# Reciprocal of the softmax row sums on VectorE instead of logarithm and exponential on ScalarE, in the prompt part of a forgetting-attention layer

## The chip, the cores and the metric

One core of a Trainium2 chip runs the whole program. The metric is the device time of one execution in microseconds, as the median of several runs. The engines are TensorE (PE for matmuls, PEld for its weight loads), VectorE (DVE), ScalarE (ACT), GpSimd (POOL) and SyncE (SP, which here only issues transfers). Each engine works off its own queue in order, and engines wait for each other through semaphores.

## The reference

The reference is one inference step of a trunk of two layers, for a prompt of 1024 tokens and 8 x 8 sample tokens. The first layer mixes forgetting attention with RWKV-7 heads, the second is a gated DeltaNet; each is followed by a gated feed-forward with a short convolution. The change touches the attention of the prompt alone: 8 heads of width 64, one batch, with a decay from the forget gates added to the scores.

```python
def fox_attend_prompt(q, k, v, logf):
    Fk = jnp.cumsum(logf, axis=1).transpose(0, 2, 1)
    def one_block(args):
        s = jnp.einsum('bqhd,bkhd->bhqk', qi, k, preferred_element_type=F32) * scale
        s = s + Fq[..., :, None] - Fk[..., None, :]
        s = jnp.where(kpos[None, :] <= qpos[:, None], s, -jnp.inf)
        p = jax.nn.softmax(s, axis=-1)
        return jnp.einsum('bhqk,bkhd->bqhd', p.astype(v.dtype), v)
...
o_a = o.reshape(B, T, FOX_W) * jax.nn.sigmoid(og)
```

## The kernel before, in words

The program is a chain of phases, each with its own block of code for every engine, and a phase begins when the one before it has ended on all engines. `fox_heads` (line 1236) is the phase of the prompt's attention. It runs once.

After a prologue (gates, decays, transposes for the first head) the phase runs a loop over heads h = -1 to 7 and steps s = 0 to 11, written out on every engine in the same order. A head has two groups of 512 queries, G = 0 (steps 0 to 3, four tiles of 128 keys) and G = 1 (steps 4 to 11, eight tiles). `group_of` gives group, key tile and first valid column of a step. Of a key tile on the diagonal only 512, 384, 256 or 128 columns are computed.

In a step the engines do this:

- TensorE makes a row-wise score product of the next head (`score`, lines 1521 to 1523, in eight of the twelve steps), which serves to find row maxima; the turned score product of this head's step (`score_turned`, lines 1535 to 1538, into one of two banks ST); and the value products of the step two before (`value`, lines 1552 to 1554, the lag is `LAG = 2`). Transposes of the next heads' queries, keys and maxima go through one more bank, PP.
- ScalarE takes the exponential of the turned scores twice, once in full precision into `pr` (line 1698) and once rounded into `phi` (line 1701), and copies transposed queries, keys and maxima out of PP (lines 1627 to 1645).
- VectorE reduces the row maxima (line 1740), makes the low part `plo = pr - phi` (line 1757), the low parts of queries and keys (line 1735), and arranges the maxima (lines 1750 and 1751).
- GpSimd normalizes coming rows (`root`, `norm`, `gain_keys`).

The value products of a group accumulate in one bank, O, of 128 partitions by 512 columns. The value operand has 64 columns of values and 64 of ones, so one half of O's partitions holds the numerators (`own_rows`) and the other half the row sums, 64 times over (`sums`). There is one bank O for all groups: the first value product of the next group overwrites it.

When the last value product of a group has been issued (semaphore `summed`), three things happen. In `invert` (lines 1648 to 1657) ScalarE writes the logarithm of the sums into `rb` and raises `logd`, then the exponential of minus that and raises `inverted`. In `gated` (lines 1760 to 1764) VectorE multiplies the numerators by the output gate held in `foxT` and raises `muled`. In `finish` (lines 1444 to 1452) GpSimd multiplies `foxT` by `rb` and raises `finished`. `value` waits in steps 0 and 4, ahead of the first value product of a group, until `logd` and `muled` are both there for the group before. The trace names `rb` by the buffer it lies in, trunk_xT, and O by fh_O.

Places in the order: `invert` of a group G = 0 stands at the beginning of step 6 of its head, ahead of that step's exponentials, and that of G = 1 at step 2 of the next head. `gated` stands in the same steps, behind that step's maximum and the low part of the step before. TensorE's first value product of the next group is issued in the same steps too, behind the step's score products. `finish` stands one step later. After the last head all three come once more.

Of the kernel before, what the change touches and what calls it, by code (L numbers as in the profile page):

```python
# [24 lines left out]
ACT = mybir.ActivationFunctionType  # L25
# [13 lines left out]
H, DH = 8, 64  # L39
# [1196 lines left out]
def fox_heads(nc, C, p, q_gain, k_gain, b_f, spare, sog_in, v_in, foxT, sgs, qTs, kTs, lfs, fk, fv, flf, page_table, table,  # L1236
# [35 lines left out]
    with Phase(nc, "fh") as ph:  # L1272
# [17 lines left out]
        rb = V[:, SEQ + RING * W:SEQ + (RING + 2) * W].rearrange("p (r w) -> p r w", r=2)  # L1290
# [7 lines left out]
        O, PP = ph.ps("O", [P, 512]), ph.ps("PP", [P, 512])  # L1298
# [1 line left out]
        frow_in = [ph.sem(f"frow_in{b}") for b in range(RING)]  # L1300
        (gains_in, gcol_in, fv_out, sgs_in, fl_in, zeroed, z_made, nabbed, logged, lf_done, lf_out, squared, meaned, rooted,
         normed, ko_done, ko_out, pp_done, act_out, dve_out, opened, v_high, v_low, ones_set, frow_out, scored,
         maxed, z_set, wide, expd, high, low, summed, logd, muled, inverted, finished, masked, e_made, dve_step, act_step,
         pool_step) = (ph.sem(s) for s in (
             "gains_in", "gcol_in", "fv_out", "sgs_in", "fl_in", "zeroed", "z_made", "nabbed", "logged", "lf_done", "lf_out",
             "squared", "meaned", "rooted", "normed", "ko_done", "ko_out", "pp_done", "act_out", "dve_out", "opened",
             "v_high", "v_low", "ones_set", "frow_out", "scored", "maxed", "z_set", "wide", "expd", "high",
             "low", "summed", "logd", "muled", "inverted", "finished", "masked", "e_made", "dve_step", "act_step",
             "pool_step"))
        block = ph.block()  # L1310

        def group_of(s):

            G, kt = (0, s) if s < 4 else (1, s - 4)
            return G, kt, max(0, kt - 4 * G) * P

        def lanes(h):

            own_rows = slice(h % 2 * DH, h % 2 * DH + DH)
            return own_rows, slice(DH - h % 2 * DH, 2 * DH - h % 2 * DH)  # L1320
# [151 lines left out]
        def _(pe):  # L1472
# [68 lines left out]
            def value(g):  # L1541
                h, s = divmod(g, 12)
                G, kt, o = group_of(s)
                n = 2 * h + G
                if s in (0, 4):
                    pe.wait_ge(logd, n)
                    pe.wait_ge(muled, n)
                pe.wait_ge(low, g + 1)
                at, b, last = kt * PAIRS + h // 2, h % 2, s in (3, 11)
                w1 = v1[:, at, b:b + 2, :].rearrange("p a d -> p (a d)")  # L1550
                w0 = v0[:, at, b:b + 2, :].rearrange("p a d -> p (a d)")
                pe.matmul(O[:, o:], w1, phi[:, g % RING, o:], start=(kt == 0), stop=False)
                pe.matmul(O[:, o:], w1, plo[:, g % RING, o:], start=False, stop=False)
                pe.matmul(O[:, o:], w0, phi[:, g % RING, o:], start=False, stop=last).then_inc(summed, 1)
# [20 lines left out]
            for h in range(-1, H):  # L1575
                for s in range(12):
                    if h + 1 < H and s in UNIT:
                        score(h + 1, UNIT[s])
                    g = 12 * h + s
                    if h >= 0:  # L1580
                        score_turned(h, s)
                    if g >= LAG:
                        if g == LAG:
                            pe.wait_ge(v_low, 2)
                        value(g - LAG)
                    if s in (0, 3) and h + 2 < H:
                        turn("q", h + 2, s // 3)
                    if s in (5, 9) and h + 2 < H:
                        turn("k", h + 2, (s - 5) // 4)
                    if s in (0, 5) and h + 2 == H:  # L1590
                        turn_samples(s // 5)
                    if s == 1 and h >= 0:
                        turn_maxima(h, 1)
                    if s == 7 and h + 1 < H:
                        turn_maxima(h + 1, 0)
            for g in range(12 * H - LAG, 12 * H):
                value(g)

        @block.scalar
        def _(act):  # L1600
# [6 lines left out]
            def square(j, x):  # L1607
                src, dst = part(j, x)
                act.wait_ge(rows_in[j % 2][x], 16 * (j // 2 + 1))
                if j >= 2:  # L1610
                    act.wait_ge(meaned, 2 * (j - 1) + x + 1)
                act.activation(dst, src, ACT.Square).then_inc(squared, 1)
# [7 lines left out]
            def high_rows(kind, h, half):  # L1620

                r, cols = h % RING, slice(half * W, (half + 1) * W)
                act.wait_ge(pp_done, place[kind, h, half] + 1)
                if kind == "q" and half == 0 and h >= RING:
                    act.wait_ge(wide, (h - RING + 1) * 12)
                if kind == "q":
                    act.activation(A[:DH, r, cols], PP[:DH], ACT.Copy, scale=gcol[:DH, 0:1]).then_inc(e_made, 1)
                    src, dst = A[:DH, r, cols], Q2[:DH, r, cols]
                else:
                    act.activation(B[:DH, r, cols], PP[:DH], ACT.Copy, scale=gcol[:DH, 1:2]).then_inc(e_made, 1)  # L1630
                    src, dst = B[:DH, r, cols], B[DH:, r, cols]
                act.wait_ge(e_made, 4 * h + 2 * "qk".index(kind) + half + 1)
                act.copy(dst, src).then_inc(act_out, 1)

            def samples(x):
                act.wait_ge(pp_done, place["s", x, 0] + 1)
                for q in range(2):
                    ins = act.activation((qTs, kTs)[x][q * DH:(q + 1) * DH],
                                         PP[:DH, q * PAIRS * NS:(q + 1) * PAIRS * NS].rearrange("p (m t) -> p m t", t=NS),
                                         ACT.Copy, scale=gcol[:DH, x:x + 1])  # L1640
                ins.then_inc(act_out, 1)

            def maxima(h, G):
                act.wait_ge(pp_done, place["z", h, G] + 1)
                act.copy(Q2[E0:E0 + 4, h % RING, G * W:(G + 1) * W], PP[E0:E0 + 4]).then_inc(z_set, 1)
                act.sem_inc(act_out, 1)

            def invert(h, G):

                own_rows, sums = lanes(h)  # L1650
                n = 2 * h + G
                act.wait_ge(summed, 12 * h + (12 if G else 4))
                if n >= 2:
                    act.wait_ge(finished, n - 1)
                act.activation(rb[own_rows, G], O[sums], ACT.Ln).then_inc(logd, 1)
                act.wait_ge(logd, n + 1)
                act.activation(rb[own_rows, G], rb[own_rows, G], ACT.Exp, scale=-1.0).then_inc(inverted, 1)
            act.wait_ge(sog_in, 16)
            for half in range(2):
                act.activation(sog[:, 4 * half:4 * half + 4, :], sog[:, 4 * half:4 * half + 4, :], ACT.Sigmoid)\  # L1660
# [25 lines left out]
            for h in range(-1, H):  # L1686
                for s in range(12):
                    g = 12 * h + s
                    if s == 2 and h > 0:
                        invert(h - 1, 1)  # L1690
                    if s == 6 and h >= 0:
                        invert(h, 0)
                    if h >= 0:
                        _, _, o = group_of(s)
                        act.wait_ge(wide, g + 1)
                        if g >= RING:
                            act.wait_ge(low, g - RING + 1)
                        act.activation(pr[:, g % RING, o:], ST[g % 2][:, o:], ACT.Exp).then_inc(expd, 1)
                        if g >= RING:
                            act.wait_ge(summed, g - RING + 1)  # L1700
                        act.activation(phi[:, g % RING, o:], ST[g % 2][:, o:], ACT.Exp).then_inc(high, 1)
                    if s in (0, 3) and h + 2 < H:
                        high_rows("q", h + 2, s // 3)
                    if s in (5, 9) and h + 2 < H:
                        high_rows("k", h + 2, (s - 5) // 4)
                    if s in (0, 5) and h + 2 == H:
                        samples(s // 5)
                    if s == 1 and h >= 0:
                        maxima(h, 1)
                    if s == 7 and h + 1 < H:  # L1710
                        maxima(h + 1, 0)
                    if s in (2, 7) and h % 2 == 0 and h < 6:
                        square(h // 2 + 2, s // 7)
            invert(H - 1, 1)

        @block.vector
        def _(dve):
# [40 lines left out]
                    .then_inc(low, 1)  # L1758

            def gated(h, G):  # L1760
                own_rows, _ = lanes(h)
                dve.wait_ge(summed, 12 * h + (12 if G else 4))
                o = foxT[own_rows, h // 2, G * W:(G + 1) * W]
                dve.tensor_tensor(o, O[own_rows], o, ALU.mult).then_inc(muled, 1)
            dve.memset(gcol[DH:, :], 1.0)
# [18 lines left out]
            sums = PP[:, :NT * H].rearrange("p (t h) -> p t h", h=H)  # L1784
# [16 lines left out]
            for h in range(-1, H):  # L1801
                for s in range(12):
# [15 lines left out]
                    if s in (4, 9) and h % 2 == 0 and h < 6:  # L1818
                        mean(h // 2 + 2, int(s == 9))
            low_part(12 * H - 1)  # L1820
            gated(H - 1, 1)


# [2759 lines left out]
```

## Time and profile before

| what | value |
|---|---|
| median of 3 runs | 4213.0 us (4205.28 to 4213.45) |
| profiled execution | 4209.58 us, span 4208.0 us |
| granted TensorE clock over the span | 0.918 |
| instructions | 64508 |
| stage of the change | about 1045 to 1280 us of the span |

The profile is of one execution. Busy time is given for each engine; lines of the form L1655 are lines of the kernel. "Idle before" is the time the engine stood still directly ahead of an instruction, with what ended the wait. The granted clock is a share of 2.4 GHz, so 0.50 is 1.2 GHz. The timeline gives the start and the duration of single instructions in microseconds from the start of the span.

### The profile page before, as it was taken

What the parts mean: (1) busy time and instruction counts of PE and PEld (TensorE: products, weight loads), DVE (VectorE), ACT (ScalarE), POOL (GpSimd) and SP (SyncE); (2) the same over time, 40 slices, a digit from 0 to 9 for tenths busy, and PEclk for the clock granted to TensorE, in tenths of its full rate; (3) what the DMA queues carried; (4) which work ended last, traced back from release to release, by engine and by line L of the source; (5) the groups of instructions that cost most, each with busy time, mean ns of one, the idle gap of its engine ahead of it and who ended that gap; (6) DMA issues with size and microseconds to landing.
All of it is one profiled execution on the core that took longest, in us unless ns stands there. A gap on an engine that the chain in (4) does not pass through costs nothing. (4 is left out here: it accounts for less than half of the span.)

```text
span 4208.0 us, 64508 instructions
## 1 busy us (share of the span) xinstructions
PE 3700.9 (88%) x23773; PEld 3511.9 (83%) x23773; DVE 2318.0 (55%) x4107; ACT 1034.3 (25%) x1911; POOL 1301.8 (31%) x1034
## 2 busy tenths in 40 slices
PE   8999488865778989999998899867877999999996
PEld 8999277753656889999998899757876999999996
DVE  3155677634553256656555665237864366555654
ACT  2000233215774221111111222014541111111113
POOL 4221333323213333333323233215543233232321
PEclk9999689966898999999999999878997999999998
DMA  5244311022007411011111122222332111111101
GB/s 182 78 150 144 106 46 45 8 64 75 17 11 260 148 42 61 30 54 35 55 35 31 52 89 86 83 69 67 86 77 76 40 51 55 35 50 40 50 30 52
DMA packets 372301, 290.81 MB, mean 69 GB/s; under 512 B 100815, under 2 KB 338703, under 8 KB 371781
## 3 DMA queue, kind: packets, MB, share of 16 engines
q1 hardware_dynamic: 322072, 214.51, 17.6%
q10 hardware_dynamic: 44940, 57.32, 4.0%
q0 software_dynamic: 5120, 16.78, 1.1%
q8 instruction: 99, 1.62, 0.2%
q14 instruction: 70, 0.57, 0.0%
HBM read 216.46 MB, written 74.06 MB: 69 GB/s over the span
## 5 line engine op out<-in xcount | busy, mean ns | idle before, releaser
L1037 PE MATMUL fup_acc<-ffn_high,w_wh 128*128 128x364 f32 (+1 forms) x2112 | 700.9, 332 | 19.7 <-DVE ffn_low L1157 15.0
L1038 PE MATMUL fup_acc<-ffn_low,w_wh 128*128 128x364 f32 (+1 forms) x2112 | 699.1, 331 | 0.0
L1039 PE MATMUL fup_acc<-ffn_high,w_wl 128*128 128x364 f32 (+1 forms) x2112 | 698.8, 331 | 0.0
L1213 DVE TENSOR_TENSOR trunk_xT<-fup_dn,trunk_xT 128x364 f32<-128x364 f32 x528 | 282.7, 535 | 256.7 <-PE fup_dn L1069 256.7
L1037 PEld LDWEIGHTS fup_acc<-ffn_high,w_wh 128*128 128x128 f32 x2112 | 401.3, 190 | 23.4 <-issue 9.4
L1038 PEld LDWEIGHTS fup_acc<-ffn_low,w_wh 128*128 128x128 f32 x2112 | 401.5, 190 | 0.0
L1039 PEld LDWEIGHTS fup_acc<-ffn_high,w_wl 128*128 128x128 f32 x2112 | 401.2, 190 | 0.0
L1067 PE MATMUL fup_dn<-fup_gh,fup_dh 128*128 128x364 f32 (+1 forms) x1056 | 346.8, 328 | 0.0
L1068 PE MATMUL fup_dn<-fup_gl,fup_dh 128*128 128x364 f32 (+1 forms) x1056 | 346.2, 328 | 0.0
L1069 PE MATMUL fup_dn<-fup_gh,fup_dl 128*128 128x364 f32 (+1 forms) x1056 | 345.8, 327 | 0.0
L354 PE MATMUL p_acc<-p_wh,even_in_high 128*128 128x296 f32 (+1 forms) x936 | 281.9, 301 | 9.0 <-DVE even_in_low L393 6.4
L355 PE MATMUL p_acc<-p_wl,even_in_high 128*128 128x296 f32 (+1 forms) x936 | 282.2, 301 | 0.0
L356 PE MATMUL p_acc<-p_wh,even_in_low 128*128 128x296 f32 (+1 forms) x936 | 281.0, 300 | 0.0
L954 POOL TENSOR_TENSOR w_wl<-w_ws,w_wh 128x1024 fp32r<-128x1024 f32 x108 | 259.6, 2403 | 8.7
L1121 ACT ACTIVATE fup_conv<-fup_hp,fup_cur 128x1024 f32<-128x1024 f32 x88 | 109.6, 1245 | 577.0 <-DVE fup_hs L1188 577.0
L971 POOL COPY fup_cur<-ffn_taps 128x4 f32 (+1 forms) x88 | 16.5, 188 | 709.3 <-DVE fup_conv L1202 709.3
L1201 DVE SCALAR_TENSOR_TENSOR fup_conv<-fup_hp,fup_cur,fup_conv 128x1024 f32<-128x1024 f32 x176 | 225.3, 1280 | 3.1
L952 POOL CAST w_wh<-w_ws 128x1024 fp32r<-128x1024 f32 x108 | 126.9, 1175 | 318.0 <-PE fup_acc L1039 258.2
L1185 DVE TENSOR_TENSOR fup_hp<-fup_acc,fup_rs 128x364 f32<-128x364 f32 (+1 forms) x264 | 125.4, 505 | 158.0 <-PE fup_acc L1039 146.7
L1068 PEld LDWEIGHTS fup_dn<-fup_gl,fup_dh 128*128 128x128 f32 x1056 | 198.6, 188 | 0.0
L1067 PEld LDWEIGHTS fup_dn<-fup_gh,fup_dh 128*128 128x128 f32 x1056 | 198.2, 188 | 0.1
L1069 PEld LDWEIGHTS fup_dn<-fup_gh,fup_dl 128*128 128x128 f32 x1056 | 198.1, 188 | 0.0
(778 smaller groups left out, 8626.9 us busy)
## 6 DMA issues: line engine op xcount, KB each, us to landing
w_ws<-in_ffn_w_up SPq DMA_DIRECT2D x88, 512.0 KB, 3.8
fup_ds<-in_ffn_w_down SPq DMA_DIRECT2D x22, 1024.0 KB, 5.7
fs_kp<-in_cache_fox_k SPq DMA_DIRECT2D x64, 256.0 KB, 5.4
fs_vp<-in_cache_fox_v POOLq DMA_DIRECT2D x64, 256.0 KB, 5.3
ev<-p_o ACTq DMA_DIRECT2D x104, 148.0 KB, 1.8
p_ws<-in_ev_w_in SPq DMA_DIRECT2D x12, 1184.0 KB, 6.8
qkv<-gqkv_conv ACTq DMA_DIRECT2D x24, 544.0 KB, 2.7
w_ws<-in_od_w_in SPq DMA_DIRECT2D x24, 512.0 KB, 4.1
```

The costliest lines, as they stand in the source:

```text
L354: pe.matmul(ps, xh[:, k, cols], wh[:, b, k], start=(k == 0), stop=False)
L355: pe.matmul(ps, xh[:, k, cols], wl[:, b, k], start=False, stop=False)
L356: mm = pe.matmul(ps, xl[:, k, cols], wh[:, b, k], start=False, stop=(k == KD - 1))
L954: pool.tensor_tensor(wl[:, b], ws[:, b], wh[:, b], ALU.subtract).then_inc(low, 1)
L1037: pe.matmul(ps, wh[:, b, k], xh[:, k, c0:c0 + w_], start=(k == 0), stop=False)
L1038: pe.matmul(ps, wh[:, b, k], xl[:, k, c0:c0 + w_], start=False, stop=False)
L1039: mm = pe.matmul(ps, wl[:, b, k], xh[:, k, c0:c0 + w_], start=False, stop=(k == KD - 1))
L1067: pe.matmul(ps, dh[:, s, cols], gh[:, s, c0:c0 + w_], start=(s == 0), stop=False)
L1068: pe.matmul(ps, dh[:, s, cols], gl[:, s, c0:c0 + w_], start=False, stop=False)
L1069: mm = pe.matmul(ps, dl[:, s, cols], gh[:, s, c0:c0 + w_], start=False, stop=(s == 1))
L1201: dve.scalar_tensor_tensor(cp, hp[:, b, j:j + SEQ], cur[:, b, j:j + 1], cp, ALU.mult, ALU.add)
L1213: dve.tensor_tensor(xT[:, t, c0:c0 + w_], dn[m % 2][:, :w_], xT[:, t, c0:c0 + w_], ALU.add).then_inc(added, 1)
```

## The change

ScalarE's `invert` and the semaphore `logd` are taken out, with the three places that called it. VectorE's `gated` now takes the reciprocal of the row sums, straight from the accumulator bank into `rb`, ahead of the gating product, and raises `inverted` for it. With the reciprocal goes the wait that `invert` had, for the product on GpSimd that last read that part of `rb`. TensorE's first value product of a group waits for `inverted` in place of `logd`.

```diff
@@ value, on TensorE
                 if s in (0, 4):
-                    pe.wait_ge(logd, n)
+                    pe.wait_ge(inverted, n)
                     pe.wait_ge(muled, n)
@@ on ScalarE
-            def invert(h, G):
-
-                own_rows, sums = lanes(h)
-                n = 2 * h + G
-                act.wait_ge(summed, 12 * h + (12 if G else 4))
-                if n >= 2:
-                    act.wait_ge(finished, n - 1)
-                act.activation(rb[own_rows, G], O[sums], ACT.Ln).then_inc(logd, 1)
-                act.wait_ge(logd, n + 1)
-                act.activation(rb[own_rows, G], rb[own_rows, G], ACT.Exp, scale=-1.0).then_inc(inverted, 1)
...
-                    if s == 2 and h > 0:
-                        invert(h - 1, 1)
-                    if s == 6 and h >= 0:
-                        invert(h, 0)
...
-            invert(H - 1, 1)
@@ gated, on VectorE
             def gated(h, G):
-                own_rows, _ = lanes(h)
+                own_rows, sums = lanes(h)
                 dve.wait_ge(summed, 12 * h + (12 if G else 4))
+                if 2 * h + G >= 2:
+                    dve.wait_ge(finished, 2 * h + G - 1)
+                dve.reciprocal(rb[own_rows, G], O[sums]).then_inc(inverted, 1)
                 o = foxT[own_rows, h // 2, G * W:(G + 1) * W]
                 dve.tensor_tensor(o, O[own_rows], o, ALU.mult).then_inc(muled, 1)
```

## Rows read from the trace of the kernel before

**Rows 1.** The page's busy time, share and instructions of each engine, whole span.
```profile
PE 3700.9 (88%) x23773; PEld 3511.9 (83%) x23773; DVE 2318.0 (55%) x4107; ACT 1034.3 (25%) x1911; POOL 1301.8 (31%) x1034
```

**Rows 2.** Busy time by window, attention stage: PE, PEld, DVE, ACT, POOL, clock, DMA.
```profile
1045.00:1280.00 235.00, 181.18 (x888) 136.84 (x886) 134.29 (x221) 180.20 (x315) 52.80 (x31) 0.86 0.07 15
```

**Rows 3.** TensorE's waits in the stage: total us, times, longest.
```profile
PE fh_O L1552 <- ACT trunk_xT L1655: 26.8, 13, 2.8
PE fh_O L1552 <- DVE fh_plo L1757: 15.3, 13, 2.5
PE fh_O L1552 <- DVE even_mix_foxT L1764: 5.0, 2, 2.6
```

**Rows 4.** Groups by line in the stage, ScalarE and VectorE: count, busy us, mean ns.
```profile
L1764 DVE TENSOR_TENSOR even_mix_foxT<-fh_O,even_mix_foxT 64x512 f32<-64x512 f32 x16 | 11.0, 685 | 0.9 <-PE fh_O L1554 0.6
...
L1655 ACT ACT_TABLE_LOAD x16 | 20.5, 1283 | 0.3
L1657 ACT ACT_TABLE_LOAD x16 | 20.5, 1283 | 0.3
L1657 ACT ACTIVATE trunk_xT<-trunk_xT 64x512 f32<-64x512 f32 x16 | 10.1, 629 | 0.2
L1655 ACT ACTIVATE trunk_xT<-fh_O 64x512 f32<-64x512 f32 x16 | 9.5, 592 | 0.2
```

**Rows 5.** Reciprocals of other stages, by source line: minimum/median/maximum in ns.
```profile
L2115 DVE RECIPROCAL fs_ri<-fs_rs x8: 164/164/165, 1305.2 to 1392.3; 128x1 f32<-128x1 f32 x8
L4052 DVE RECIPROCAL gd_rm<-gd_mk x32: 165/166/167, 2806.3 to 3066.4; 128x2 f32<-128x2 f32 x32
L3453 DVE RECIPROCAL odd_gdn_beta<-gg_eb x1: 602/602/602, 2790.4 to 2790.4; 128x72 f32<-128x72 f32 x1
```

**Rows 6.** Timeline, first and seventh boundary A: start us, duration us, instruction.
```profile
1049.62 0.59 ACT L1655 ACTIVATE trunk_xT<-fh_O 64x512 f32<-64x512 f32 x1
1049.87 0.68 DVE L1764 TENSOR_TENSOR even_mix_foxT<-fh_O,even_mix_foxT 64x512 f32<-64x512 f32 x1
1050.65 0.77 PE L1552 MATMUL fh_O<-fh_phi,fh_v 128*128 128x512 f32 x1 [2.40 <-DVE even_mix_foxT L1764]
...
1239.79 0.68 DVE L1764 TENSOR_TENSOR even_mix_foxT<-fh_O,even_mix_foxT 64x512 f32<-64x512 f32 x1
1240.57 0.47 PE L1552 MATMUL fh_O<-fh_phi,fh_v 128*128 128x512 f32 x1 [1.76 <-ACT trunk_xT L1655]
```

**Rows 7.** Timeline, first boundary B and the last head's boundary A.
```profile
1071.15 0.68 DVE L1764 TENSOR_TENSOR even_mix_foxT<-fh_O,even_mix_foxT 64x512 f32<-64x512 f32 x1
1072.32 0.50 PE L1552 MATMUL fh_O<-fh_phi,fh_v 128*128 128x512 f32 x1 [1.78 <-ACT trunk_xT L1655]
...
1264.66 0.69 DVE L1764 TENSOR_TENSOR even_mix_foxT<-fh_O,even_mix_foxT 64x512 f32<-64x512 f32 x1
1265.78 0.80 PE L1552 MATMUL fh_O<-fh_phi,fh_v 128*128 128x512 f32 x1 [1.58 <-ACT trunk_xT L1655]
```

**Rows 8.** Timeline, boundary B into the last head, and the stage's end.
```profile
1255.29 0.68 DVE L1764 TENSOR_TENSOR even_mix_foxT<-fh_O,even_mix_foxT 64x512 f32<-64x512 f32 x1
1257.28 0.50 PE L1552 MATMUL fh_O<-fh_phi,fh_v 128*128 128x512 f32 x1 [2.53 <-ACT trunk_xT L1655]
...
1275.93 0.69 DVE L1764 TENSOR_TENSOR even_mix_foxT<-fh_O,even_mix_foxT 64x512 f32<-64x512 f32 x1 [0.64 <-PE fh_O L1554]
1278.87 1.26 POOL L1452 TENSOR_TENSOR even_mix_foxT<-even_mix_foxT,trunk_xT 64x512 f32<-64x512 f32 x1 [9.84 <-ACT trunk_xT L1657]
```

**Rows 9.** Timeline, TensorE's low-part waits in the steps after a boundary B.
```profile
1079.88 0.33 PE L1552 MATMUL fh_O<-fh_phi,fh_v 128*128 128x128 f32 x1 [0.75 <-DVE fh_plo L1757]
...
1235.25 0.39 PE L1552 MATMUL fh_O<-fh_phi,fh_v 128*128 128x256 f32 x1 [0.25 <-DVE fh_plo L1757]
```

**Rows 10.** Busy time by window, after the first boundary A and the fifth boundary B.
```profile
1050.00:1056.00 6.00, 5.35 (x15) 4.17 (x16) 1.24 (x2) 4.88 (x9) 1.87 (x2) 0.50 0.00 0
1202.00:1208.00 6.00, 4.66 (x29) 3.31 (x27) 5.02 (x8) 5.34 (x12) 2.28 (x2) 1.00 0.01 1
```

More of the change, by code:

```diff
@@ L1302, in fox_heads @@
          normed, ko_done, ko_out, pp_done, act_out, dve_out, opened, v_high, v_low, ones_set, frow_out, scored,
-         maxed, z_set, wide, expd, high, low, summed, logd, muled, inverted, finished, masked, e_made, dve_step, act_step,
+         maxed, z_set, wide, expd, high, low, summed, muled, inverted, finished, masked, e_made, dve_step, act_step,
          pool_step) = (ph.sem(s) for s in (
@@ L1307, in fox_heads @@
              "v_high", "v_low", "ones_set", "frow_out", "scored", "maxed", "z_set", "wide", "expd", "high",
-             "low", "summed", "logd", "muled", "inverted", "finished", "masked", "e_made", "dve_step", "act_step",
+             "low", "summed", "muled", "inverted", "finished", "masked", "e_made", "dve_step", "act_step",
              "pool_step"))
```

## The prediction

> **What bounds the kernel now.** The page's totals come first [rows 1]: over the whole span TensorE is busy 88% of the time, ScalarE 25%, VectorE 55%. That average says nothing of this change, since all that it touches runs in one stage, the prompt part of attention, once in the program, from about 1045 to 1280 us. So the second view is the busy times of that stage alone [rows 2]: in 235 us TensorE is busy 181.2, ScalarE 180.2, VectorE 134.3, GpSimd 52.8, and the mean granted clock is 0.86. Two engines stand at 77%. Which of them sets the pace is told by the third view, what TensorE waited for in the stage [rows 3]: 26.8 us on ScalarE's logarithm (line 1655) in 13 waits, 5.0 us on VectorE's gating product (line 1764) in 2, and 15.3 us on the low part of the weights (line 1757). The reader is to see that all of the first two lie at one kind of place, the first value product of a group (line 1552), which may overwrite the accumulator bank O only when the old row sums and the old numerators have been read from it. There are 16 groups (8 heads, two halves); I call the end of a half G=0 a boundary A (step 6 of the head) and of G=1 a boundary B (step 2 of the next head). Between boundaries TensorE has work queued nearly throughout, so a boundary that frees the bank later moves everything behind it, and one that frees it earlier brings it forward.
>
> **What is removed.** Sixteen times on ScalarE: a table load, the logarithm, a table load, the exponential [rows 4]: 1.283 + 0.592 + 1.283 + 0.629 = 3.79 us, in all 60.6 us of its busy time. Only the first half of that, 1.283 + 0.592 = 1.88 us to the end of the logarithm, stands on TensorE's path; the second half keeps ScalarE from the next step's exponentials and GpSimd from its product (line 1452), but TensorE has score and value products of earlier steps meanwhile.
>
> **What is added.** Sixteen reciprocals on VectorE, 64 x 512, in front of the gating product. The stage has no reciprocal; the nearest rows are of other stages [rows 5]: 164 ns for one column, 166 ns for two, 602 ns for 72. Between 1 and 72 columns that is (602 - 164) / 71 = 6.17 ns a column, more than four times what the gating product takes: 685 ns for 512 columns, 1.34 ns a column even if nothing of it is fixed [rows 4]. At 512 columns I get 164 + 511 x 6.17 = 3.32 us. The bounds: from below the 0.685 us of the gating product itself, which reads the same bank with the same shape; from above the 72-column row in strict proportion, 602 x 512 / 72 = 4.28 us. I take 3.32, as the only long reciprocal in the trace is on that line and neighbouring VectorE work gives me no reason for proportion.
>
> The Trainium skill (VectorE: DVE Perf Modes, First, the fixed hardware budget) says that a reciprocal runs as an iterated divide with a repeat count of 8. Read as eight cycles an element at the 0.96 GHz of that page, this is an estimate of 4.27 us for 512 columns, with which the sum below would end near 4276. The row of 72 columns gives 6.17 ns and not 8.3, so by the trace the page's count is not the price; but it speaks against a cheap reciprocal.
>
> **What that does at a boundary A** [rows 6]. In the first head VectorE ends its low part and starts the gating product at 1049.87, ScalarE's logarithm starts at 1049.62, and TensorE goes on at 1050.65: the two readers come out level, and here the gating product is even the last. Now the reciprocal starts where the product did, the product follows, and TensorE goes on about 0.10 us after the product's end (1050.65 less 1049.87 and 0.685): 3.32 + 0.685 + 0.10 = 4.11 us after the old start of the product instead of 0.78. VectorE does not come to that place sooner for ScalarE being free: just ahead in its queue stand the maximum of a score product that TensorE makes in the same step, and the low part behind it. So a boundary costs 4.11 - 0.78 = 3.33 us. There are seven A boundaries of heads 1 to 7 with TensorE resuming 0.77 to 0.80 us after the product's start (first and last shown), in all 23.3 us.
>
> **At a boundary B** [rows 7]. VectorE is earlier here, since ScalarE copies the row maxima first: product at 1071.15, TensorE on at 1072.32, 1.17 us later. Six B boundaries and the last head's A have 1.04 to 1.23 (first and last shown), mean 1.14: 7 x (4.11 - 1.14) = 20.8 us. The last head's start [rows 8] has the product at 1255.29 and TensorE at 1257.28: 4.11 - 1.99 = 2.1 us. The end of the stage, also [rows 8], waits for no matmul: product at 1275.93, GpSimd's last product at 1278.87 after the exponential; now it starts at 1275.93 + 3.32 + 0.685 + 0.08 = 1280.0, 1.2 us later. Sum at the boundaries: 23.3 + 20.8 + 2.1 + 1.2 = 47.4 us.
>
> **What comes back.** While VectorE works on the reciprocal, ScalarE makes the next exponentials, so the first low part follows the product at once. That helps only where TensorE waits for a low part within a few steps after a boundary B; five such waits, from 0.75 us to 0.25 us (first and last shown), hold 3.4 us [rows 9]. The other low-part waits, some 12 us of the 15.3, come, but for one, in step 11 behind VectorE work that follows TensorE's own transposes, so they move along. I take back 3 us, at most 8 if part of the second kind goes too.
>
> **The clock.** In the stage the granted clock was 0.86 on the mean [rows 2], so 235 x 0.14 x 2 = 66 us ran at 1.2 GHz instead of 2.4. These stretches follow TensorE's idle time at boundaries: it is 0.50 after the first boundary A and 1.00 after the fifth boundary B [rows 10]; read through stretch by stretch, it fell at 12 of 15 boundaries, and the three without a fall are B boundaries with under 1.9 us of idle. With 4.7 to 6 us of idle at each I expect a fall at all 15: 66 x 3 / 12 = 16 us more at half speed, of which half is lost, 8; some of it passes in the idle time itself. I take 6 us, between 0 and 16 (all fifteen as long as the longest single one, 6.7 us: (100 - 66) / 2).
>
> **The new wait and the queues.** VectorE now waits for GpSimd's product of the group before last (finished) ahead of the reciprocal. That product ends a full half head, some 12 us or more, before, so the wait costs nothing; were it late, the low parts and maxima behind it would stand, and TensorE with them. Behind the 3.32 us on VectorE stand the maximum and low part of the next step. Their customers are TensorE's next scores and values, which are themselves held at the bank, so nothing is added to the boundary's price. GpSimd gets its product 1 to 2 us later than now in most groups; nothing waits for it but the store-back and the wait just named. No DMA is moved. Work after the stage moves as a whole.
>
> **The sum.** 47.4 - 3 + 6 = 50.4 us. The profiled execution took 4209.6 us (span 4208.0 and 1.6 around it), which gives 4260.0; the median of the runs shown is 4213.0, 3.4 above, which would give 4263. I forecast 4261 us.
>
> **The rivals.** (1) The reciprocal costs its upper bound, 4.28 us: 16 x 0.96 = 15 us more, 4276. For it: only one long reciprocal exists to fit a line to. Against: the short ones fix the line's start at 164 ns.
> (2) The low-part waits go too, because ScalarE has 60 us less to do: 12 us less than the forecast, 4249. Against: ScalarE was idle, waiting for TensorE, ahead of most of them.
> (3) Not slower: the reciprocal streams a column at the pace of the product, 0.685 us. Then TensorE goes on 0.685 + 0.685 + 0.10 = 1.47 us after the old product start: 0.69 later at seven A, 0.33 later at seven, 0.5 earlier once, 1.5 earlier at the end: 5 us, less 3 that comes back, with no longer idle for the clock: 4212, no measurable change. It decides from a reciprocal of about 1.0 us downward: 47.4 - 3 = 44.4 us falls to 8 when each of the 16 is 2.3 us shorter than 3.32. Against it: 72 columns alone take 0.60 us.
> (4) Faster: a reciprocal as in (3), and ScalarE's exponentials, now 1.9 us earlier after each boundary, shorten the 15.3 us of low-part waits by most of it: 4200. It needs both.
> That ScalarE keeps loading tables is no rival: the logarithm is the only function in the loop that brought loads [rows 4].
>
> **How the numbers follow.** Forecast (boundaries priced by the line, with its clock bounds) 0.70, (1) 0.14, (2) 0.08, (3) 0.05, (4) 0.03. A measurement of this kernel can tell about 0.2%, 8 us, from no change. Slower by more than that: 0.70 + 0.14 + 0.08 = 0.92; within it 0.05; faster 0.03. The range: below, the forecast with 8 us taken back and the clock at 0, 47.4 - 8 = 39 on 4209.6: 4249, less 2 for the spread of the runs: 4247; above, rival (1) with a little more of the clock: 4280.
>
> **What would show it.** Right: sixteen reciprocals of about 3.3 us; no table load in the loop, ScalarE some 60 us less busy; TensorE's waits at line 1552 all on the gating product, sixteen less one of 4.5 to 6 us, together near 78 us where it was 31.8; the stage some 50 us longer and the rest of equal length. Wrong: a reciprocal near 0.7 us; VectorE reaching the reciprocal earlier than the product started before, in steps counted from TensorE's resuming; low-part waits vanishing.

## The result and the profile after

The changed kernel takes 4268.9 us (median of 4 runs, 4264.1 to 4277.6), the kernel before 4211.5 us in the runs beside it: some 57 us more. The ratio estimated from the runs is 1.0146, 95% interval 1.0128 to 1.0163; the quotient of the two medians is 1.0136, inside that interval. The profiled execution has a span of 4264.5 us against 4208.0.

The change does what it says. First the page's busy time of the changed kernel, then the groups by line on VectorE in the stage (count, busy us, mean ns, idle before; this view ends at 1340 us, before the sixteenth gating product).

```profile
PE 3715.7 (87%) x23773; PEld 3528.8 (83%) x23773; DVE 2356.6 (55%) x4123; ACT 975.3 (23%) x1847; POOL 1302.2 (31%) x1034
```

```profile
L1749 DVE RECIPROCAL trunk_xT<-fh_O 64x512 f32<-64x512 f32 x16 | 53.7, 3356 | 1.1 <-PE fh_O L1554 0.6
...
L1751 DVE TENSOR_TENSOR even_mix_foxT<-fh_O,even_mix_foxT 64x512 f32<-64x512 f32 x15 | 10.3, 689 | 0.5
```

ScalarE is 59.0 us less busy than in [rows 1], with 64 instructions fewer, and no table load is left in the stage; the reciprocals take 3.356 us each. Now what TensorE waited for in the stage (total us, times, longest), which answers to [rows 3].

```profile
PE fh_O L1552 <- DVE trunk_xT L1749: 63.0, 12, 6.1
PE fh_O L1552 <- DVE even_mix_foxT L1751: 16.8, 3, 6.0
PE fh_O L1552 <- DVE fh_plo L1741: 12.8, 10, 2.5
```

The two waits at the bank hold 79.8 us where they held 31.8, so 48.0 us are there; the low-part waits went down by 2.5. The profile names the reciprocal for 12 of the 15 waits at the bank, but the timeline has TensorE going on 0.10 us after the end of the gating product at all 15: the product that stands behind the reciprocal is still the last to end. To see the whole, the next views take the stage of each kernel from the loop's first value product to the end of GpSimd's last product: start and end, length, busy time of PE, PEld, DVE, ACT and POOL with counts, granted clock, DMA share, GB/s. The kernel before, then the changed one.

```profile
1040.50:1280.13 239.63, 185.68 (x917) 140.66 (x915) 137.47 (x228) 183.88 (x323) 52.92 (x31) 0.86 0.07 15
```

```profile
1043.10:1342.29 299.19, 199.49 (x916) 153.26 (x915) 183.57 (x244) 124.56 (x258) 54.73 (x31) 0.78 0.06 12
```

The stage is 59.6 us longer, the rest of the program 3.1 us shorter. In those 59.6 us TensorE is idle 45.8 us more (239.63 - 185.68 = 53.95 before, 99.70 after) and busy 13.8 us more, with the same matmuls: at a clock of 0.78 on the mean instead of 0.86, 299.2 x 0.22 x 2 = 132 us of the stage ran at 1.2 GHz instead of 67. So the loss has two parts, some 46 us of standing and some 14 us of slower matmuls.

One boundary in the timeline, the first A, answers to [rows 6]; the busy time by window after the fifth B to [rows 10].

```profile
1051.82 0.68 DVE L1741 TENSOR_TENSOR fh_plo<-trunk_xT,fh_phi 128x512 fp32r<-128x512 f32 x1
1052.53 3.36 DVE L1749 RECIPROCAL trunk_xT<-fh_O 64x512 f32<-64x512 f32 x1
1055.92 0.68 DVE L1751 TENSOR_TENSOR even_mix_foxT<-fh_O,even_mix_foxT 64x512 f32<-64x512 f32 x1
1056.70 0.76 PE L1552 MATMUL fh_O<-fh_phi,fh_v 128*128 128x512 f32 x1 [5.92 <-DVE even_mix_foxT L1751]
```

```profile
1240.00:1246.00 6.00, 5.80 (x19) 4.58 (x20) 1.47 (x5) 1.12 (x3) 2.27 (x2) 0.50 0.01 3
```

The reciprocal starts right behind the low part, where the product stood, and TensorE resumes 4.17 us after its start; at the other 14 boundaries it is 4.17 to 4.18. After the fifth B, where the kernel before kept the full clock, TensorE now runs at half.

### The profile page after: what moved, and what is told of

The parts are those of the page before. It is cut to its first block and busy times, and to the rows that moved or that the text cites. A ratio compares the mean times of both kernels' runs of the same rounds, so it can differ in the third digit from the quotient of the medians.

```text
span 4264.5 us, 64460 instructions
## 1 busy us (share of the span) xinstructions
PE 3715.7 (87%) x23773; PEld 3528.8 (83%) x23773; DVE 2356.6 (55%) x4123; ACT 975.3 (23%) x1847; POOL 1302.2 (31%) x1034
## 5 line engine op out<-in xcount | busy, mean ns | idle before, releaser
L1037 PE MATMUL fup_acc<-ffn_high,w_wh 128*128 128x364 f32 (+1 forms) x2112 | 700.5, 332 | 19.2 <-DVE ffn_low L1157 14.5
```

The costliest lines, as they stand in the source:

```text
L1037: pe.matmul(ps, wh[:, b, k], xh[:, k, c0:c0 + w_], start=(k == 0), stop=False)
```

## The experiments

The theory after the result: the price is the time for which VectorE holds the accumulator bank against TensorE, plus the clock that TensorE loses by standing. Against it stood these rivals: the cost is in the hand-over and not in the length of the reciprocal; it is the 54 us of added VectorE work, wherever it stands; the clock is a bystander; ScalarE's relief hides a further loss, or a gain. All times are medians, all ratios against the kernel before in the same comparison; they are estimated from its runs and can lie up to 0.0011 from the quotient of the medians.

| kernel | us | ratio to before, 95% | stage us | TensorE idle us | busy us | clock |
|---|---|---|---|---|---|---|
| before | 4208.0 to 4211.5 | | 239.6 | 54.0 | 185.7 | 0.86 |
| changed | 4268.9 | 1.0146 (1.0128 to 1.0163) | 299.2 | 99.7 | 199.5 | 0.78 |
| reciprocal of 256 columns | 4240.8 | 1.0067 (1.0051 to 1.0084) | 267.3 | 74.9 | 192.4 | 0.82 |
| reciprocal of 64 columns | 4210.9 | 1.0001 (0.9990 to 1.0011) | 235.7 | 56.7 | 179.0 | 0.89 |
| ScalarE kept at its old work | 4265.6 | 1.0132 (1.0113 to 1.0151) | 299.1 | 99.7 | 199.4 | 0.78 |
| changed, TensorE filled | 4238.5 | 1.0056 (1.0038 to 1.0074) | 262.6 | 39.8 | 222.9 | 0.98 |
| before, TensorE filled | 4198.3 | 0.9979 (0.9969 to 0.9989) | 232.8 | 32.3 | 200.5 | 0.91 |
| sums copied out | 4211.5 | 1.0005 (0.9994 to 1.0015) | 245.5 | 59.1 | 186.4 | 0.85 |
| copied early | 4206.4 | 0.9989 (0.9977 to 1.0000) | 233.9 | 50.2 | 183.7 | 0.87 |
| copied early, reciprocal late | 4221.0 | 1.0031 (1.0022 to 1.0041) | 251.8 | 60.6 | 191.2 | 0.83 |
| one reciprocal for two heads | 4188.8 | 0.9946 (0.9930 to 0.9963) | 214.7 | 41.1 | 173.5 | 0.92 |
| logarithm for two heads, ScalarE | 4200.2 | 0.9975 (0.9965 to 0.9985) | 228.1 | 52.2 | 175.9 | 0.89 |

Stage, busy time and clock are the windows of one profile each, idle is length less busy. Three of the profiled executions lie off their medians: 4245.0 us for the changed kernel filled, 4190.5 for the kernel before filled, and 4199.5 for one reciprocal for two heads.

**The length of the reciprocal.** Two kernels shorten it, leave out the inverse of the other columns, and change nothing else (the first is shown, the second has 64 in place of 256):

```diff
-                dve.reciprocal(rb[own_rows, G], O[sums]).then_inc(inverted, 1)
+                dve.reciprocal(rb[own_rows, G, :256], O[sums, :256]).then_inc(inverted, 1)
```

> The reciprocal covers 256 of the 512 columns; the inverse of the other half of each group's queries is left out. By the line through the trace's reciprocals it takes 164 ns + 255 x 6.2 ns = 1.75 us instead of 3.36. Theory (the reciprocal holds the accumulator bank against TensorE): each of 15 boundaries and the end is 1.6 us shorter, 26 us in all, and up to 8 us more if TensorE's clock falls for a shorter time: 4235 to 4243 us where the changed kernel has 4269. Rival (the cost is in the order of the waits, in the hand-over between engines, not in the length of the reciprocal): no change, 4265 to 4273.

> The reciprocal covers 64 of the 512 columns; the inverse for the other 448 queries of a group is left out. By the line of the trace it takes 0.56 us. Theory (length of the bank hold): 16 x 2.8 us = 45 us less than the changed kernel at the boundaries, and the clock falls no longer than in the kernel before: 4210 to 4222 us, so that ScalarE's 60 us less are worth nothing that can be measured. Rival (ScalarE's relief is a gain that the long reciprocal hides): 4190 to 4205.

The reciprocals by source line (minimum/median/maximum in ns), of 256 and of 64 columns:

```profile
L1749 DVE RECIPROCAL trunk_xT<-fh_O x16: 1750/1755/1760, 1052.2 to 1306.1; 64x256 f32<-64x256 f32 x16
```

```profile
L1749 DVE RECIPROCAL trunk_xT<-fh_O x16: 550/555/560, 1054.3 to 1277.8; 64x64 f32<-64x64 f32 x16
```

With 3.356 for 512 columns that is (3356 - 1755) / 256 = 6.25 ns a column and the same between 64 and 256, a straight line, so length is the dose. The kernel's time answers: 4210.9, 4240.8, 4268.9 us at 0.555, 1.755, 3.356 us. TensorE's idle time in the stage goes 56.7, 74.9, 99.7, that is 18.2 us for 16 x 1.2 = 19.2 us and 24.8 for 16 x 1.6 = 25.6: nearly one to one. The hand-over rival is out. At 64 columns the changed kernel is level with the kernel before. TensorE's waits at the bank are still longer there, 27.6 + 10.7 = 38.3 us against 31.8:

```profile
PE fh_O L1552 <- DVE trunk_xT L1749: 27.6, 11, 3.3
PE fh_O L1552 <- DVE fh_plo L1741: 13.1, 11, 2.5
PE fh_O L1552 <- DVE even_mix_foxT L1751: 10.7, 4, 3.1
```

So some 6.5 us of waiting are made up for elsewhere: the low-part waits are 2.2 us shorter, and TensorE is busy 6.7 us less at its clock of 0.89. Whether a freed ScalarE has a part in that was not tested at this length; the next run tests it at 512 columns.

**ScalarE's relief by itself.** The changed kernel, with the old logarithm and exponential put back on a tile that nobody reads (the main lines):

```diff
+                act.wait_ge(summed, 12 * h + (12 if G else 4))
+                act.wait_ge(act_step, n + 5)
+                act.activation(spent[own_rows], spent[own_rows], ACT.Ln).then_inc(logd, 1)
+                act.wait_ge(logd, n + 1)
+                act.activation(spent[own_rows], spent[own_rows], ACT.Exp, scale=-1.0).then_inc(act_step, 1)
```

> The changed kernel, with ScalarE made to do its old work for nobody: at the old places it waits for the last value product and takes a logarithm and an exponential of a tile of its own, with the four table loads' time as before; no engine waits for them. Theory (ScalarE stands idle at the boundary anyway while VectorE holds the bank): no change against the changed kernel, 4262 to 4275 us. Rival (freeing ScalarE gave part of the loss back): 4277 to 4295.

4265.6 us against 4268.9: not slower, and the intervals of the two ratios overlap (1.0113 to 1.0151 and 1.0128 to 1.0163). Its stage by window shows ScalarE at 185.4 us where the changed kernel has 124.6, and TensorE at the same idle time; TensorE's waits for the low part are the same too:

```profile
1040.20:1339.25 299.05, 199.37 (x916) 153.15 (x915) 185.45 (x244) 185.37 (x323) 54.14 (x31) 0.78 0.06 12
```

```profile
PE fh_O L1553 <- DVE fh_plo L1759: 12.8, 10, 2.5
```

So the 61 us taken off ScalarE are worth nothing here, where VectorE holds the bank for 4 us at a time.

**VectorE's work, or its place.** ScalarE copies the sums out of the bank, TensorE waits for the copy and the product, and the reciprocal follows the product, from the copy (against the changed kernel, shortened; the reciprocal ahead of the product goes):

```diff
 # TensorE, value
-                    pe.wait_ge(inverted, n)
+                    pe.wait_ge(copied, n)
 # ScalarE, at the old places of invert
+                act.copy(rb[own_rows, G], O[sums]).then_inc(copied, 1)
 # VectorE, behind gated
+                dve.wait_ge(copied, 2 * h + G + 1)
+                dve.reciprocal(rb[own_rows, G], rb[own_rows, G]).then_inc(inverted, 1)
```

> ScalarE copies the row sums out of the bank in the place where the logarithm stood (no table load), TensorE waits for the copy and the gating product, and VectorE takes the reciprocal from that copy, behind the product, in the same step. VectorE's work is that of the changed kernel. Theory (bank hold): TensorE's waits at the first value product go back to 25 to 32 us, clock as before: 4200 to 4213 us. Rival (54 us more of VectorE work delays low parts and maxima wherever it stands): 4240 to 4265.

4211.5 us, level with the kernel before, while VectorE does as much as in the changed kernel. Its stage by window, and TensorE's waits:

```profile
1045.00:1290.50 245.50, 186.38 (x917) 140.31 (x915) 191.56 (x244) 134.12 (x275) 55.22 (x31) 0.85 0.07 14
```

```profile
PE fh_O L1552 <- DVE fh_plo L1755: 26.9, 23, 3.0
PE fh_O L1552 <- issue: 13.6, 8, 2.5
...
PE fh_O L1552 <- DVE even_mix_foxT L1762: 6.1, 3, 2.4
PE fh_O L1552 <- ACT trunk_xT L1655: 5.7, 4, 1.5
```

VectorE's busy time is 191.6 us against 183.6, and the waits at the bank are back at 13.6 + 6.1 + 5.7 = 25.4 us, with those that the profile gives no releaser for; all eight of these stand at the first value product of a group. So it is the place and not the work that cost 57 us. The work is not free: low-part waits are 26.9 us instead of 12.8. ScalarE is also some 50 us less busy than in the kernel before; whether that hides a part of this cost was not tested.

**The clock.** TensorE makes score products that nobody reads ahead of its wait, 18 in the changed kernel (shown) and 7 in the kernel before:

```diff
                 if s in (0, 4):
+                    if n:
+                        pe.wait_ge(high, g + LAG)
+                        for _ in range(18):
+                            pe.matmul(ST[(g + LAG + 1) % 2][:], B[:, h % RING, :P], A[:, h % RING, :W], start=True, stop=True)
                     pe.wait_ge(inverted, n)
```

> The changed kernel, but at 15 group boundaries TensorE makes 18 score products of 512 columns that nobody reads (about 3.9 us at full clock) ahead of its wait for the bank, in place of standing still. Nothing is left out. Theory (some 14 us of the 57 are matmuls at half clock after the longer idle times): the stretches at 1.2 GHz, about 128 us of the stage, shrink to under 50 us, and the time falls by 15 to 40 us, to 4229 to 4254, although TensorE has 58 us more of work. Rival (the clock is a bystander; the waits alone make the time): no gain, 4265 to 4285.

> The kernel before, with 7 score products of 512 columns that nobody reads (1.5 us at full clock) ahead of TensorE's wait for the logarithm at 15 boundaries. Theory (the kernel before too runs about 65 us of this stage at 1.2 GHz because TensorE stands still 1.8 to 2.6 us at a time): fewer falls of the clock, 8 to 25 us less than the kernel before: 4185 to 4203 us. Rival (idle times of this length do not set the clock): 4208 to 4216.

Stage of the changed kernel filled, then of the kernel before filled:

```profile
1052.40:1315.03 262.63, 222.88 (x1186) 173.11 (x1185) 185.01 (x244) 123.89 (x259) 54.94 (x31) 0.98 0.06 14
```

```profile
1035.80:1268.59 232.79, 200.52 (x1022) 152.94 (x1020) 139.10 (x228) 183.05 (x323) 53.10 (x31) 0.91 0.07 15
```

The filled kernel makes 270 matmuls more and is 30.4 us faster than the changed kernel: its clock is 0.98 and 10 us of its stage ran at 1.2 GHz instead of 132. Its 270 fillers take 65.1 us of TensorE's 222.9, so all its other matmuls take 157.8 us where the changed kernel needs 199.5. This shows that the clock is a cause and not a bystander, and that it costs more than the 13.8 us by which it differs between the two kernels, since the kernel before pays for it too: filled, it is 0.9979 of itself, about 9 us. The reciprocal stands ahead of the bank's release as before in the filled kernel, and it stays slower than the kernel before.

**Freeing the bank early.** The copy and the product one step earlier, where the last value product has just been issued (VectorE's part, against the kernel that copies the sums out; ScalarE's copy moves in the same way):

```diff
-                    if s == 2 and h > 0:
+                    if s == 1 and h > 0:
                         gated(h - 1, 1)
-                    if s == 6 and h >= 0:
+                    if s == 5 and h >= 0:
                         gated(h, 0)
+                    if s == 2 and h > 0:
+                        inverse(h - 1, 1)
+                    if s == 6 and h >= 0:
+                        inverse(h, 0)
```

> As the kernel that copies the sums out, but the copy on ScalarE and the gating product on VectorE stand one step earlier (steps 5 and 1), where the last value product has just been issued; the reciprocal stays in steps 6 and 2. Theory (TensorE's idle time at the boundaries and the clock that falls after it are the stage's loss, in the kernel before too): waits at the boundaries under 8 us, fewer stretches at 1.2 GHz, 4160 to 4195 us, below both kernels; VectorE at some 188 us of work then is near the stage's length. Rival (the boundary wait only hides work that is late anyway): 4200 to 4215, the waits turning up at the low part.

4206.4 us, within the rival's range and not the theory's. TensorE's waits show why, and the timeline of one boundary B (VectorE and GpSimd, then TensorE's late value product):

```profile
PE fh_O L1552 <- DVE fh_plo L1755: 39.2, 31, 3.9
...
PE fh_O L1552 <- issue: 1.3, 4, 0.4
...
PE fh_O L1552 <- ACT trunk_xT L1655: 1.0, 1, 1.0
PE fh_O L1552 <- DVE even_mix_foxT L1762: 1.0, 2, 0.7
```

```profile
1138.25 3.34 DVE L1767 RECIPROCAL trunk_xT<-trunk_xT 64x512 f32<-64x512 f32 x1
1141.51 0.62 DVE L1738 TENSOR_REDUCE fh_mx<-fh_S 128x1 f32<-128x512 f32 x1
1141.66 1.26 POOL L1452 TENSOR_TENSOR even_mix_foxT<-even_mix_foxT,trunk_xT 64x512 f32<-64x512 f32 x1 [9.11 <-DVE trunk_xT L1767]
1142.16 2.64 DVE L1748 CAST fh_Z<-fh_mx 128x4 fp32r<-128x4 f32 x1
1142.88 1.89 POOL L1426 TENSOR_TENSOR trunk_xT<-trunk_xT,fh_rstd 128x1024 f32<-128x1024 f32 x1
1144.84 0.17 DVE L1749 TENSOR_TENSOR fh_Z<-fh_mx,fh_Z 128x4 fp32r<-128x4 f32 x1
1144.92 0.42 DVE L1755 TENSOR_TENSOR fh_plo<-trunk_xT,fh_phi 128x256 fp32r<-128x256 f32 x1
...
1145.40 0.58 PE L1552 MATMUL fh_O<-fh_phi,fh_v 128*128 128x256 f32 x1 [3.91 <-DVE fh_plo L1755]
```

The boundary waits are all but gone, 3.3 us are left of 32, and waits turn up again at the low parts: 39.2 us. The boundary shown has one of the two longest, and the reciprocal is only the smaller part of it. TensorE begins to wait at 1141.49 and the reciprocal ends at 1141.59; then come the maximum and a cast of 2.64 us, which takes 0.17 in the changed kernel:

```profile
L1734 DVE CAST fh_Z<-fh_mx 128x4 fp32r<-128x4 f32 x14 | 2.4, 172 | 0.5
```

The long cast lies over two operations of GpSimd, of which the first is the product that the reciprocal has just let go, and ends with the second. Taken over the stage, 17 operations of VectorE take over 0.25 us longer than the shortest of their line and shape, and all 17 lie over an operation of GpSimd. That lengthening makes up 11.0 of the 39.2 us (1.1 of 15.3 in the kernel before, 0.9 of 12.8 in the changed one), while TensorE's low-part waits overlap the reciprocals themselves for 3.9 us. So it is not shown that the 54 us in VectorE's queue make the low parts late by their length; what the reciprocal sets off on GpSimd has a part. No run takes GpSimd's work away, and like operations overlap it without being longer, so this cause is argued and not shown.

**Where the reciprocal stands.** The same kernel with the reciprocals two steps down VectorE's queue, in steps 4 and 8:

> The kernel with the early copy and the early product, its 16 reciprocals moved two steps down VectorE's queue (to steps 8 and 4). Theory (VectorE's queue holds 54 us of reciprocals wherever they stand; only their number or length helps): 4198 to 4210 us, low-part waits 33 to 45 us. Rival (the place in the queue is what makes the low parts late): low-part waits near 20 us, 4185 to 4195.

4221.0 us, more than either side expected. TensorE's waits:

```profile
PE fh_O L1552 <- DVE fh_plo L1755: 33.0, 26, 3.1
PE fh_O L1552 <- DVE even_mix_foxT L1762: 19.3, 8, 3.8
```

The place does matter, in the other direction: in step 4 the reciprocal stands ahead of the product of step 5, and the wait at the bank is back, 19.3 us in 8 waits, one at each A; the first head, with no reciprocal in its step 4, has the one of 0.28 us.

**Half the reciprocals.** Its cost goes by columns, and a head fills only 64 partitions. The copied sums of an even head wait for the odd head's; one reciprocal and one product on GpSimd serve both, in every second place (VectorE's part, against the kernel with the early copy):

```diff
+                if h % 2 == 0:
+                    return
                 dve.wait_ge(copied, 2 * h + G + 1)
-                dve.reciprocal(rb[own_rows, G], rb[own_rows, G]).then_inc(inverted, 1)
+                dve.reciprocal(rb[:, G], rb[:, G]).then_inc(inverted, 1)
```

> As the kernel with the early copy and the early product, but one reciprocal for two heads: the copied sums of an even head wait for those of the odd head, whose rows fill the other 64 partitions, and one reciprocal of 128 x 512 and one product of GpSimd serve both. VectorE does 8 reciprocals of 3.36 us instead of 16. Theory (what kept the early copy from gaining was the 54 us of reciprocals in VectorE's queue ahead of the low parts): low-part waits fall from 39 us to 20 to 28, time 4180 to 4198 us. Rival (the low parts are late for the product's new place): waits stay near 39, 4200 to 4210.

In the other kernel ScalarE inverts the pair, in steps 4 and 8, with logarithm and exponential:

> Early copy and early product, and the inverse of the copied sums by ScalarE's logarithm and exponential, for two heads at once (8 pairs of table loads instead of 16, 128 x 512, in step 8 and step 4), off TensorE's path. VectorE makes no reciprocal. Theory (once the bank is freed early, the stage's length is a matter of which engine's queue delays the low parts): low-part waits under the 31 us of the paired reciprocal on VectorE, 15 to 25 us, time 4175 to 4192 us. Rival (ScalarE's 30 us delay the exponentials as much as VectorE's 27 us delay the low parts): 4186 to 4200.

The reciprocals of 128 partitions by source line, then TensorE's waits with the paired reciprocal and with the paired logarithm:

```profile
L1769 DVE RECIPROCAL trunk_xT<-trunk_xT x8: 3336/3345/3352, 1091.1 to 1265.1; 128x512 f32<-128x512 f32 x8
```

```profile
PE fh_O L1553 <- DVE fh_plo L1756: 30.9, 27, 2.5
```

```profile
PE fh_O L1553 <- DVE fh_plo L1769: 25.0, 20, 3.2
PE fh_O L1553 <- ACT trunk_xT L1656: 10.2, 4, 3.4
...
PE fh_ST L1536 <- ACT fh_phi L1704: 6.1, 4, 2.8
```

The paired reciprocal takes 4188.8 us, 0.9946 (0.9930 to 0.9963) of the kernel before and the best of all. The time is in the range forecast, the low-part waits at 30.9 us are above the 20 to 28 expected; the clock, 0.92, did part of it. The kernel halves two things at once, the reciprocals and GpSimd's products. Of the 8.3 us of low-part waits that went, 6.0 are the lengthening of VectorE's operations over GpSimd's (11.0 us with 16 reciprocals, 5.0 with 8). So the gain is that of the pairing, and how much of it is the shorter queue of reciprocals was not tested apart. With the paired logarithm the time lies at the edge of the rival's range (4200.2 us): low-part waits fall to 25.0, but the copy behind the logarithm (line 1656) and the exponentials (line 1704) are late by 16.3 us, so ScalarE's queue loses what VectorE's gained.

## Why the prediction was right, and where it was not

Forecast 4261 us, measured 4268.9, in the range and on the side forecast. By its steps:

- **The reciprocal's price** was 3.32 us by a line through [rows 5], and is 3.356. Strict proportion, rival (1), is out.
- **The boundaries.** TensorE was to resume 4.11 us after the reciprocal's start and does after 4.17 to 4.18, at all 15; the waits at line 1552 were to be near 78 us and are 79.8. The two kernels with a shorter reciprocal show that this is cause and not only sequence.
- **What comes back** was put at 3 us, the low-part waits fell by 2.5. Rival (2), that more of them vanish because ScalarE has less to do, is out: with ScalarE's work put back the time does not rise and these waits stay at 12.8 us. So what took the 2.5 us off is not ScalarE's lighter load; the step's reason, that it makes exponentials during the longer hold, was not tested apart.
- **The clock** is the term that was mis-sized: 6 us forecast, 13.8 measured, inside its bound of 16 (which its own working makes 17). Falls at all 15 boundaries were forecast and came. But the step counted three more falls of the old mean length, 16 us more at 1.2 GHz, and the stage has some 65 us more. Read stretch by stretch, the stretches at half clock that lie at boundaries add up to 116 us over 15, 7.7 each, against 61 over 12, 5.1 each, and three more (one in the kernel before) follow low-part waits of 2.0 to 2.5 us. So the falls at boundaries got longer, on the mean to more than the longest single one that the bound was built on. That the cost still stayed inside the bound is luck in part: of the time at half clock TensorE was busy for 94 us, against 61 before, and the rest passed while it stood still. Of what lies between forecast and result this term, 7.8 us too small, is the largest; the waits are within 2 us of theirs, and the rest of the program came out 3.1 us shorter.
- **Rival (3)**, that it decides from a reciprocal of about 1.0 us, fits: at 0.555 us there is no loss, and a straight line from there to 1.755 us passes 8 us between 0.8 and 0.9, an estimate from the two runs.
- **The new wait** on GpSimd and the queues were put at nothing; in the changed kernel TensorE has no wait at line 1552 but for the three kinds shown, and VectorE's idle time ahead of the reciprocals is 1.1 us in all.

The clock stays the rougher part of the account. With the reciprocal of 64 columns TensorE stands longer than in the kernel before, 56.7 us of idle against 54.0, and yet the clock is 0.89 instead of 0.86. Which of two like stretches falls to 1.2 GHz was not settled by these runs.

## What to carry to other kernels

Price an operation that is moved to another engine by how long it holds what the bounding engine waits for, not by the busy time it saves: 61 us off ScalarE were worth nothing, 3.2 us more (48.0 / 15) at each release of the bank cost 57 with the clock that went with them. Copy a small result out of the bank, release the bank, and let the long operation follow from the copy; then make the long operation rarer, here by filling all 128 partitions, since its price goes by columns (3.34 us for 64 and for 128 partitions). Here the second step was needed, for the early copy alone came to 4206.4 us, a ratio of 0.9989. Look also at what the moved operation lets go on a third engine and what that meets. And when TensorE stands at a boundary, the price is more than the idle time, because its matmuls afterwards may run at half the clock.

## What the runs showed of the hardware

- VectorE's reciprocal takes 6.25 ns a column in float32, with some 155 ns fixed (555, 1755, 3356 ns for 64, 256, 512 columns), from the accumulator bank as from the other memory (3.34 us from the copy). The gating product of the same shape takes 0.69 us.
- VectorE's reciprocal of 512 columns takes the same time for 64 partitions and for 128 (3.34 us from the copy).
- In the kernel with the early copy a cast of 128x4 on VectorE takes up to 2.65 us, 0.17 in the changed kernel; the long ones lie over operations of GpSimd. Why is not shown.
- 270 needless matmuls made the changed kernel 30 us faster, by taking the mean granted clock of the stage from 0.78 to 0.98.
